# Spare homes for the up pieces of the next expert in a one-core decoder step

### What is the reference?

```python
x2 = x + mix @ w_out                                  # (520, 2048)
h  = rmsnorm(x2, g_ffn_norm)
# top-1 of 4 groups, then top-2 of 8 experts inside it; rows of an expert in blocks of 64
def expert_block(rows, e):                            # w_g, w_u (2048, 512), w_d (512, 2048)
    xb = h_pad[rows]
    return (silu(xb @ w_g[e]) * (xb @ w_u[e])) @ w_d[e]
y  = x2 + sum over the token's two experts of gate * its row of expert_block
out = rmsnorm(y, g_final)
```

### Which lines change?

The rows of `x2` are no longer kept through the expert stage. Once they are stored to DRAM, their place (`ms`) serves as two spare homes for the next expert's up pieces, which ScalarE copies to their old homes at the start of each block but the first (`copy_up`); VectorE's copies of the gate pieces move from the end of a block to the start of the next (`copy_gate`), so that the last block makes no copies for a block that does not come. In the loop over experts SyncE now issues down, then the next expert's gate and up. Expert 1's up pieces are loaded once `x2` is stored, its first gate piece once the first gather has landed; the last store of `x2` stands ahead of the second gate piece of expert 0, and `gtab`, the gains of the router's rows, ahead of the wait for the logits. In the tail the `x2` rows are read back into the spare places as soon as the last expert's copies are made; the low rows wait for these. ScalarE does one Sqrt ahead of the final norms, and the last tile is normed and stored in two halves.

```diff
-        ahead_at = [at["V"] + 1664, ea + XW + DM + 100]
+        ahead_at = [at["V"] + 1664, ea + XW + DM + 100, ms, ms + 4096]
+        home_at = [at["W"], at["W"] + 12288, at["W"] + 4096, at["W"] + 8192]
...
-        f_low = [view(at["W"] + 4096 + DM * i, DM) for i in range(4)] + [view(at["W"], DM)]
-        f_high = [view(at["X"] + 1600 + DM * i, DM) for i in range(4)] + [view(at["W"] + DM, DM)]
-        fx = x2_of[0:4] + [view(at["W"] + 12288, DM)]
-        fg, fjunk = view(at["W"] + 12288 + DM, DM), view(at["V"] + 1664, DM)
+        f_low = [view(at["W"] + 4096 + DM * i, DM) for i in range(4)] + [view(ahead_at[2] + DM, DM)]
+        f_high = [view(at["X"] + 1600 + DM * i, DM) for i in range(4)] + [view(ahead_at[3] + DM, DM)]
+        fx = [view(ahead_at[j] + DM * i, DM) for j in (1, 0) for i in range(2)] + [view(ahead_at[2], DM)]
+        fg, fjunk = view(ahead_at[3], DM), xsc
...  load_chunk (SyncE)
-                    dst = wu[c] if i >= 2 else wnext[c] if ahead_of else wg[c]
+                    dst = wnext[i] if ahead_of else (wg + wu)[i]
...  SyncE, ahead of and in the loop over experts
-            load_chunk(3, 0)
-            for c in range(2):
-                load_chunk(c, 0, False)
+            load_chunk(3, 0, False)
+            load_chunk(0, 0, False)
             store_x2(3)
-
+            load_chunk(1, 0, False)
+            sp.dma_start(gtab, t["g_ffn"].rearrange("o (p k) -> (o p) k", k=16)).then_inc(s_gc, 16)
             sp.wait_ge(s_lgr, 1)
             load_chunk(1, 1)
             sp.wait_ge(s_x2st, 16 * 8)
+            for i in (2, 3):
+                load_chunk(i, 1)
+            sp.wait_ge(s_gat[0], 16)
             load_chunk(0, 1)
-            sp.dma_start(gtab, t["g_ffn"].rearrange("o (p k) -> (o p) k", k=16)).then_inc(s_gc, 16)
             sp.wait_ge(s_tab, 1)
             with sp.Fori(1, NE - 1) as e:
                 done = sp.value_load(base_i[0:1, bass.ds(e, 1)], min_val=1, max_val=NBLK)
-                for i in range(2, 6):
+                for i in (4, 5):
                     sp.wait_ge(s_fr[i], done)
                     load_chunk(i, e)
-                for i in range(2):
+                for i in range(4):
                     sp.wait_ge(s_copied[i], done)
                     load_chunk(i, e + 1)
             last_base = sp.value_load(base_i[0:1, NE - 1:NE], min_val=1, max_val=NBLK)
-            for i in range(2, 6):
+            for i in (4, 5):
                 sp.wait_ge(s_fr[i], last_base)
                 load_chunk(i, NE - 1)
             more = more_blocks(sp)
 
             low = y_rows.rearrange("(t j) n -> t j n", j=4)
-            sp.wait_ge(s_copied[1], more + NE)
+            for i in range(4):
+                if i % 2 == 0:
+                    sp.wait_ge(s_copied[1 - i // 2], last_base)
+                sp.dma_start(fx[i], x2_rows[P * i:P * i + P, 0:DM]).then_inc(s_x[i], 16)
+            sp.wait_ge(s_copied[2], last_base)
             sp.dma_start(fx[4][0:NS], x2_rows[SEQ:T, 0:DM]).then_inc(s_flow, 16)
+            sp.wait_ge(s_copied[3], last_base)
             sp.dma_start(fg, t["g_final"].to_broadcast([P, DM])).then_inc(s_gc, 16)
...  TensorE, expert(n)
-                    if i < 2 and not first(n):
+                    if not first(n):
                         pe.wait_ge(s_copied[i], n)
...  ScalarE
+            def copy_up(n):
+                loaded = act.value_load(loads_i[0:1, bass.ds(n, 1)], min_val=16, max_val=16 * NE)
+                newer = act.value_load(newer_i[0:1, bass.ds(n, 1)], min_val=0, max_val=1)
+                for c in (2, 3):
+                    old = home_at[c]
+                    act.wait_ge(s_ld[c], loaded)
+                    act.wait_ge(s_fr[c], n)
+                    A(view(old, 4096), arena[:, bass.ds(newer * (ahead_at[c] - old) + old, 4096)], ACT.Copy
+                      ).then_inc(s_copied[c], 1)
             def expert(n, j, it):
                 scale_rows(n + 1, 1 - j, it + j)
+                if not first(n):
+                    if type(n) is int:
+                        act.wait_ge(s_tab, 1)
+                    copy_up(n)
                 act.wait_ge(s_gdone, n + 1)
...
+            A(fstat[:, 0, 5:6], eps, ACT.Sqrt)
...  VectorE: the copies of gate move from the end of expert(n) to the start of the next
+            def copy_gate(n):
...
             def expert(n, j, it):
+                if not first(n):
+                    copy_gate(n)
...
-                loaded = dve.value_load(loads_i[0:1, bass.ds(n + 1, 1)], min_val=16, max_val=16 * NE)
-                newer = dve.value_load(newer_i[0:1, bass.ds(n + 1, 1)], min_val=0, max_val=1)
-                for c in range(2):
-                    old = (at["W"], at["W"] + 12288)[c]
-                    dve.wait_ge(s_ld[c], loaded)
-                    dve.wait_ge(s_fr[c], n + 1)
-                    dve.tensor_copy(view(old, 4096), arena[:, bass.ds(newer * (ahead_at[c] - old) + old, 4096)]
-                                    ).then_inc(s_copied[c], 1)
```

More of the change, by code:

```diff
@@ L240, in build @@
         s_tab = sem("block_tables_ready")
-        s_behind, s_loads = sem("experts_behind_ready"), sem("load_counts_psum")
+        s_behind = sem("experts_behind_then_load_counts")
         s_ld = [sem(f"{n}_chunk{c}_loaded") for n in ("gate", "up", "down") for c in range(2)]
@@ L255, in build @@
         s_flow = sem("small_low_rows_loaded")
-        s_copied = [sem(f"gate_chunk{c}_copied") for c in range(2)]
+        s_copied = [sem(f"{n}_chunk{c}_copied") for n in ("gate", "up") for c in range(2)]
         s_fhigh = [sem(f"high_rows_loaded{j}") for j in range(5)]
-        s_fadd = sem("low_rows_added")
         class Cols:
@@ L327, in build @@
         yjc = [ps[:, 2 * b, :].rearrange("p (j c) -> p j c", j=CHUNK) for b in range(2)]
-        f_low = [view(at["W"] + 4096 + DM * i, DM) for i in range(4)] + [view(at["W"], DM)]
-        f_high = [view(at["X"] + 1600 + DM * i, DM) for i in range(4)] + [view(at["W"] + DM, DM)]
-        fx = x2_of[0:4] + [view(at["W"] + 12288, DM)]
-        fg, fjunk = view(at["W"] + 12288 + DM, DM), view(at["V"] + 1664, DM)
-        fstat = stat[:, 0:10].rearrange("p (s n) -> p s n", s=2)
+        f_low = [view(at["W"] + 4096 + DM * i, DM) for i in range(4)] + [view(ahead_at[2] + DM, DM)]
+        f_high = [view(at["X"] + 1600 + DM * i, DM) for i in range(4)] + [view(ahead_at[3] + DM, DM)]
+        fx = [view(ahead_at[j] + DM * i, DM) for j in (1, 0) for i in range(2)] + [view(ahead_at[2], DM)]
+        fg, fjunk = view(ahead_at[3], DM), xsc
+        fstat = stat[:, 0:12].rearrange("p (s n) -> p s n", s=2)
         TOKS = [P, P, P, P, NS]
@@ L497, in _ @@
                         sp.wait_ge(s_out, 16 * 4)
-                    load_chunk({4: 4, 8: 5, 12: 2}[n], 0)
+                    load_chunk({4: 4, 8: 5, 12: 2}[n], 0, False)
             sp.wait_ge(s_op, 16)
-            load_chunk(3, 0)
-            for c in range(2):
-                load_chunk(c, 0, False)
+            load_chunk(3, 0, False)
+            load_chunk(0, 0, False)
             store_x2(3)
+            load_chunk(1, 0, False)
+            sp.dma_start(gtab, t["g_ffn"].rearrange("o (p k) -> (o p) k", k=16)).then_inc(s_gc, 16)
             sp.wait_ge(s_lgr, 1)
@@ L543, in _ @@
             for c, i in enumerate((4, 0, 1, 2, 3)):
-                sp.wait_ge(s_fo, c + 1)
-                sp.dma_start(t["y_out"][P * i:P * i + TOKS[i], :], fx[i][0:TOKS[i], 0:DM]).then_inc(s_fst, 16)
-            sp.wait_ge(s_fst, 16 * 5)
+                for h in range(2 if c == 4 else 1):
+                    s = slice(1024 * h, 1024 * (h + 1)) if c == 4 else slice(0, DM)
+                    sp.wait_ge(s_fo, c + h + 1)
+                    sp.dma_start(t["y_out"][P * i:P * i + TOKS[i], s], fx[i][0:TOKS[i], s]).then_inc(s_fst, 16)
+            sp.wait_ge(s_fst, 16 * 6)
             sp.wait_ge(s_out, 16 * 4)
@@ L818, in _ @@
             pe.wait_ge(s_behind, 1)
-            pe.transpose(ps[0:1, 1, 0:64], behind[0:64, 0:1], ident[0:64, 0:64]).then_inc(s_loads, 1)
+            pe.transpose(ps[0:1, 1, 0:64], behind[0:64, 0:1], ident[0:64, 0:64]).then_inc(s_behind, 1)
             def turn_rows(n):
@@ L1587, in _ @@
             link(ts(more_i, upto[:, NE - 1:NE], -float(NE), None, ALU.add))
-            dve.wait_ge(s_loads, 1)
+            dve.wait_ge(s_behind, 2)
             link(dve.tensor_copy(loads_i[0:1, :], ps[0:1, 1, 0:64]))
@@ L1613, in _ @@
             link(tt(gate_w[:, :, 1:2], first_gate[:, :, 1:2], second_gate[:, :, 0:1], ALU.add))
+            def copy_gate(n):
+                loaded = dve.value_load(loads_i[0:1, bass.ds(n, 1)], min_val=16, max_val=16 * NE)
+                newer = dve.value_load(newer_i[0:1, bass.ds(n, 1)], min_val=0, max_val=1)
+                for c in range(2):
+                    old = home_at[c]
+                    dve.wait_ge(s_ld[c], loaded)
+                    dve.wait_ge(s_fr[c], n)
```

(25 more changed lines are left out.)

### What did one profiled run look like?

The page is one execution under the profiler, slowest core; times in us unless marked ns, Lnnn a source line. Parts: engine busy times, 40 slices in busy tenths (PEclk is TensorE's granted clock), DMA queues, the critical chain, the costliest instruction groups (busy, mean ns, idle before and its releaser), DMA issues.

```text
span 2040.1 us, 27606 instructions
## 1 busy us (share of the span) xinstructions
PE 1744.3 (85%) x10906; PEld 1255.9 (62%) x10907; DVE 664.0 (33%) x1174; ACT 332.4 (16%) x599; POOL 304.8 (15%) x225
## 2 busy tenths in 40 slices
PE   7999999999899999985978777878887898988780
PEld 6888888887678888873544444444444454545450
DVE  6410899634455300024121221212121222211226
ACT  4002211003632011101110110101010111111102
POOL 0691323204900000000010000001000010001000
PEclk9999999999999999996998998998899999998995
DMA  6154112235944233336999999999999699899987
GB/s 237 62 146 124 69 62 82 99 148 217 7 167 187 83 124 124 135 128 218 376 409 414 395 417 401 407 394 408 394 413 397 268 376 403 355 403 406 418 358 276
DMA packets 88917, 535.94 MB, mean 263 GB/s; under 512 B 28848, under 2 KB 37552, under 8 KB 43760
## 3 DMA queue, kind: packets, MB, share of 16 engines
q1 hardware_dynamic: 74544, 513.88, 67.6%
q0 software_dynamic: 8880, 19.17, 3.2%
q10 hardware_dynamic: 5440, 2.13, 0.7%
HBM read 517.85 MB, written 30.91 MB: 269 GB/s over the span
## 4 chain that ended last, share of the span: by engine, by line
PE 53%; DMA 38%; POOL 3%; DVE 3%; ACT 1%; issue 1%; SPq 0%; DVEq 0%; POOLq 0%; ACTq 0%
DMA arena<-w_up_in 36%; PE psum L560 35%; PE psum L855 11%; PE psum L871 2%; PE psum L689 1%; PE psum L597 1%; PE psum L830 1%; DMA arena<-y_rows 1%; PE psum L695 1%; DVE arena L1646 1%; POOL arena L1096 0%; POOL arena L1099 0%; DMA arena<-x_rows,arena 0%; DVE arena L1654 0%; PE psum L751 0%
## 5 line engine op out<-in xcount | busy, mean ns | idle before, releaser
L560 PE MATMUL psum<-arena 128*128 128x260 f32 x3328 | 734.9, 383 | 17.8 <-ACT arena L893 12.9
L560 PEld LDWEIGHTS psum<-arena 128*128 128x128 f32 x3328 | 632.8, 190 | 116.2 <-issue 10.2
L855 PE MATMUL psum<-arena 128*64 128x256 f32 x4352 | 536.9, 408 | 159.7 <-DMA arena<-w_up_in 76.1
L855 PEld LDWEIGHTS psum<-arena 128*64 128x64 f32 x4352 | 362.4, 147 | 346.5 <-issue 153.5
L871 PE MATMUL psum<-arena 128*64 128x512 f32 x1088 | 250.8, 614 | 20.7 <-ACT arena L1059 14.7
L1632 DVE COPY arena<-arena 128x4096 f32 x68 | 155.4, 2294 | 280.6 <-DMA arena<-w_gate_in 275.8
L871 PEld LDWEIGHTS psum<-arena 128*64 128x64 f32 x1088 | 78.0, 141 | 171.6 <-issue 141.2
L1624 DVE TENSOR_TENSOR arena<-arena,psum 128x256 f32<-128x256 f32 x34 | 14.3, 422 | 513.5 <-PE psum L855 513.5
L1184 POOL DMA_INDIRECT y_rows<-arena x34 | 51.2, 1505 | 844.5 <-issue 821.2
L1059 ACT ACTIVATE arena<-psum 128x256 f32<-128x256 f32 x34 | 13.1, 384 | 412.8 <-PE psum L861 412.8
L1050 ACT ACTIVATE arena<-arena 64x1024 f32<-64x1024 f32 x70 | 76.5, 1139 | 22.5 <-DMA arena<-x_rows,arena 21.1
(11 more groups left out here) (309 smaller groups left out, 1087.8 us busy)
## 6 DMA issues: line engine op xcount, KB each, us to landing
arena<-w_down_in SPq DMA_DIRECT2D x64, 2048.0 KB, 26.3
arena<-w_up_in SPq DMA_DIRECT2D x64, 2048.0 KB, 27.6
arena<-w_gate_in SPq DMA_DIRECT2D x64, 2048.0 KB, 29.5
arena<-w_in_in SPq DMA_DIRECT2D x32, 1024.0 KB, 4.8
arena<-w_out_in SPq DMA_DIRECT2D x16, 1024.0 KB, 4.8
arena<-k_cache_in SPq DMA_DIRECT2D x8, 1024.0 KB, 6.8
arena<-v_cache_in SPq DMA_DIRECT2D x8, 1024.0 KB, 4.9
arena<-y_rows SPq DMA_DIRECT2D x8, 1024.0 KB, 11.3
```

Of the source, the lines that this page charges most:

```text
L560: last = mm(pair(n)[:, h, :], w(kk), rhs(kk)[:, HALF * h:HALF * (h + 1)], start=(kk == begin), stop=(kk == kn - 1 and stop))
L855: last = mm(ps[64 * h:64 * h + 64, i // 2, 0:256], xtr[:, kk, :], w[:, kk - 8 * c, 256 * h:256 * (h + 1)], start=(kk == 0), stop=(kk == 15))
```

### What were the times without the change?

| what | value |
|---|---|
| median of 3 executions | 2038.63 us (2036.16 to 2038.95) |
| the profiled execution | 2041.92 us, its span 2040.1 us |
| busy share of the span | PE 85%, DVE 33%, ACT 16%, POOL 15% |
| queue of the loads and stores | 513.88 MB, 67.6% of 16 DMA engines' span |
| chain that ended last | PE 53%, DMA 38%, of it loads of up pieces 36% |
| GB/s in slices 23 to 31 of 40 (about 1122 to 1581 us) | 395 417 401 407 394 408 394 413 397 |
| first block's gathered rows awaited | 932.31 to 941.73 us |
| first block's gate and up products | 945.18 to 961.52 us |
| one block without waits (1743.65 to 1767.31 us) | 23.66 us |
| the tail's VectorE work per tile | high add 2.35 us, norm 2.26 us |
| ScalarE's table load in the tail | 1.28 us |

### What was expected?

The prediction took the queue streaming expert weights as the bound, 31.2 us per expert, so only its idle stretches could be won. Second blocks and tail summed as 2038.6 - 10 - 12 = 2017 us, range 2004 to 2030.

### Did it help?

The kernel now needs 0.59% more time.

The changed kernel takes 2050.11 us in the median of six executions (2046.41 to 2054.05), the kernel before 2037.5 in six beside it: the ratio is 1.0059, with a 95% interval of 1.0043 to 1.0074. It is slower by about 12 us. The profiled execution of the changed kernel took 2054.05 us, its span is 2052.2 us, against 2041.92 and 2040.1 before.

A forecast was written before the change was run, and what follows sets the result against it.

The forecast's parts named there:

- The return: Tail: 4.2 MB of x2 come back through the queue, costing 10 us.
- The other edits of the tail: Tail: useless last gate copy goes, low rows start sooner, 1.28 us table load leaves the chain, last store is halved.
- The second blocks: Experts with a second block: up fetched one expert ahead fills idle queue time, a gain of 10 us.
- from the last down piece to the end about 49 us instead of 61: Tail: x2, gains and low rows 24 us, high tile 5, four VectorE tiles at 4.6, half store; gain 12 us.
- Up is fetched one expert ahead; I estimate 7 us of idle left for each second block: Second blocks: queue idle of 16 and 8 us falls to 7 each, as the next load to wait is down.
- ScalarE's copies: Each block: two copies of 128x4096, about 4.6 us each, make a block some 26 us, still under 31.2.
- steady experts: Experts in the steady stretch: no change, as a block of some 26 us stays under the queue's 31.2 us.
- The start: Around the first block: up fills part of the hole, but the queue then waits for down; about nothing net.
- The way to slower that was named: First gather and start's down wait cost 10 us, second blocks give nothing, x2's return undoes tail: 2048 us; slower 0.06.

### Why was the prediction wrong?

The forecast was 2017 us, 22 us faster: 10 from the experts with a second block and 12 from the tail. The measured change is 12 us slower.

**Two costs of about equal size outweigh the gain of the tail's edits: the return of x2 through the DMA queue (7.5 to 12.8 us), and the spare homes of up with their copies and the new order of loads (7 to 12.4 us); the gain is 8 us.** x2's four big tiles, 4.2 MB, are read back at the end, because the up pieces took their place. They go ahead of the final gain and of the low rows of the experts' results, on a queue that is then busy (a share of 0.90 or more in windows of 10 us). With the kernel before and only the edits of the tail (x2 kept on the chip), the time was 0.9961 of before, 8 us less; with x2's return added to that and nothing else, 1.0024; the whole change is 1.0059. Added in this order the return costs 0.63%, 12.8 us, and the spare homes the remaining 0.35%, 7 us. The other order gives another split: the changed kernel with the return cut to 64 of 2048 columns took 1.0022, so the spare homes without the return cost 0.61%, 12.4 us, and the return on top of them 0.37%, 7.5 us; the end after the last up piece is then 60.8 us instead of 71.1. Both costs are clear of the intervals, but which is the larger isn't shown. Whether x2 would have cost less behind the low rows, or tile by tile beside them, was not measured.

**Where the forecast's 34 us went.** The return was priced at 10 us, and 7.5 to 12.8 were measured: this term held. The other edits of the tail were worth 22 us in the sum (a gain of 12 with the 10 for x2 already taken off) and 8 when timed with x2 kept. The second blocks were to gain 10 us; the spare homes that were to do it cost 7 to 12.

**The step that failed first: "from the last down piece to the end about 49 us instead of 61".** The savings that the prediction names (the low rows 11 us sooner, 1.28 us of table load, half a store of about 1.5) are some 14 us, against 10 for x2: that leaves 4, not 12. The 12 came from the two totals, and they had two faults.

- The two ends of it had different zero points. The 61 us of before were counted from about 1979 us (2040.1 less 61), where the queue's share begins to fall. The 49 of after were built from transfers that follow a landing. The last down piece of before landed only at 1985.9 us (issued at 1959.7, 26.2 us to landing), 54 us before the end of the span. Counted alike, the claim would have been 54 to 49.
- The terms were too small. After the last down piece landed (1969.5 plus 21.6, 1991.1 us), x2, gains and low rows took 28 us, not 24. The low adds ended 4.7 us later, where 5 were allowed for the first high tile. VectorE then took 24.0 us for the tiles, not 18.4: there are five, and the one with 8 tokens costs as much as one with 128. From its last product to the end it was 4.3 us, where a store of half the size was to take about 1.5. Together 61 us.

**The edits of the tail were judged rightly as a mechanism.** Releasing the low rows by the last block's products instead of by a useless copy brought their issue from 1990.6 to 1979.3 us in the kernel with x2 kept (from 14.6 to 5.1 us after the landing of the last up piece), and the table load of 1.28 us left the chain. In the changed kernel the queue was full of x2 when the low rows were asked for, and they took 29.3 us instead of 15.3; that the release gave nothing there is read from this trace, as no kernel with the return and without the release was timed.

**"Up is fetched one expert ahead; I estimate 7 us of idle left for each second block": this failed.** The idle time at the two was 23 us before and 26 after (12 and 14, where 7 each were forecast). In the other five traces it was 23 and 26 us with the old order of loads and 22 to 25 with the new one: no gain at all. SyncE issues in order, and it stands still for the same kind of wait on another piece. Its timeline at the first of these experts, before (start us, us, engine line, loads):

```profile
1592.83 0.34 SPq L473 DMA_DIRECT2D arena<-w_gate_in  x1
1631.46 3.78 SPq L473 DMA_DIRECT2D arena<-w_up_in  x2
```

and after:

```profile
1600.62 6.46 SPq L473 DMA_DIRECT2D arena<-w_up_in  x2
1640.89 3.81 SPq L476 DMA_DIRECT2D arena<-w_down_in  x2
```

Before, it stood at up. Behind the up piece whose landing started the block (at 1604.0 us) lay down and the next gate, four pieces, and up's place came free 27.5 us after that landing. After, it stands at down. Behind the same up piece (landed at 1603.0) lie down, the next gate and the next up, six pieces; but a block uses down last, and its place comes free only 37.9 us after the landing. At 5 us each the two pieces more carry the queue 10 us further, and it has to wait 10 us longer. At the second of these experts the time from the up landing to the free place grew from 25.7 to 41.3 us, by more than the two pieces are worth: a copy of 3.6 us now lies between the landing and the products, and the granted clock was 0.96 against 1.00. The prediction named this wait for down, and then sized what it leaves without tracing the block through its copies and products.

**ScalarE's copies: the size was overestimated, the harm underestimated.** They were taken as 4.6 us from a group of 1024 columns, and their cost as nothing; they take 3.6. The Trainium skill, "ScalarE: Activation LUTs", section "What ACT_TABLE_LOAD costs", gives 186 ns and 0.833 ns for each column, 3.6 us for 4096; the trace agrees, with 3615 ns. In steady experts they are free, as predicted, though TensorE waits for them:

```profile
PE psum L864 <- ACT arena L1069: 123.8, 56, 4.2
```

That is 123.8 us of waits in 56 places, from 1000 to 2000 us of the trace, and yet the steady stretch moves 401 GB/s against 403 before. A wait on TensorE costs nothing there, because the queue is the limit. But at a second block the queue waits for TensorE, and there a copy is on the path. With copies of 64 columns the changed kernel was 0.24% faster, about 5 us, with under 1 us gained in the tail; with x2's return cut as well, the short copies gave 0.17%, about 3.5 us. In both pairs the intervals overlap, so the size is rough. Both pairs of traces show the gap opening between 1603 and 1824 us, where the two experts with a second block run: by 7.5 us and by 3.5.

**The start was right.** Up pieces of the next expert fill the first part of the hole around the first block, and the wait for the first block's down opens another as long: a DMA share of 0.55 before and 0.54 after, over 940 to 980 us.

**The way to slower that was named** (x2's return undoes the tail, second blocks give nothing, the first gather costs 10 us: 2048 us) held in the direction of its first two parts; the gather took 9.46 us against 9.39 before. That its time came within 2 us of the measured 2050 is luck: it had 10 us from the start, where 1.0 was measured, and nothing from the tail and the stream, which lost 7.1 and 4.0. It was given a chance of 0.06, too little for a term that was known to be 10 us of queue time in front of the last consumers.

What stays open: the changed kernel with both the return and the copies cut still takes 1.0005 of before, where the tail's edits alone take 0.9961. The return of 64 columns is not nothing, the tail there was 63.0 us against 58.7, and the holes vary by some microseconds between executions. How much of those 9 us is the order of loads and how much the small pieces wasn't measured.

### What carries over to other kernels?

Giving up a resident tile for prefetch room means a transfer later; price it where it comes back. Here that was the tail, where the last consumers wait for the queue: added alone, 4.2 MB made the low rows land 10.7 us later (2010.8 instead of 2000.1). Prefetch room helps an in-order queue only if what can run ahead grows by more than the wait at the piece where it stops: count the pieces behind the landing that starts a block, and the time from it until the next place comes free, before and after the change. When a sum is made from two totals, add up the single savings too: here 4 us against 12. And when two stretches are compared, start both at the same kind of event, a landing or an issue.

### What did the runs show of the hardware?

The queue does not run dry at once, as the 16 engines end at different times. In the kernel before, its share in windows of 1 us was 0.98 from 1976 us, 0.55 from 1980 and 0.18 from 1984; the last bytes passed before 1985.25, and the last down piece landed at 1985.9. At the first expert with two blocks the share fell from 0.89 (1606 to 1608 us) until the last bytes of these loads passed before 1622.5, and the last gate piece landed at 1623.4. A share below 1 is thus not time in which nothing is on its way, and these two landings came within 1 us of the last bytes.

SyncE's timeline above has no load issued for 38 us before and 34 after. The Trainium skill, "DMA: Bandwidth & Descriptors", section "Anatomy of one DMA", on transfers that GpSimd issues, says that the DMA engines do not wait on semaphores and that such a wait happens at the issuing sequencer. The standstill of SyncE, which issues the loads here, is in line with that.

VectorE's time for a tile of tokens did not depend on how many there were: the norm of 8 x 2048 took 2.34 us, that of 128 x 2048 2.35. In the timeline of VectorE after (start us, us, line, operation, shapes):

```profile
2028.81 2.34 DVE L1678 SCALAR_TENSOR_TENSOR arena<-arena 8x2048 f32<-8x2048 f32 x1
...
2033.52 2.35 DVE L1678 SCALAR_TENSOR_TENSOR arena<-arena 128x2048 f32<-128x2048 f32 x1
```

The last store, cut to half its size, ended no sooner after VectorE's last product: 4.3 us to the end of the span (2047.9 to 2052.2) with 512 KB, and 4.3 us (2035.8 to 2040.1) with 1024 KB. The other half of that tile had been released only 1.2 us earlier, so the two stores may have run side by side; no run tells the two apart.
